# A hybrid decoder trunk on eight cores: the first chunk's linear unit moved in front of its attention, and the rotary's half exchange given to ScalarE

**Trace summary.** How to read it: one execution, slowest core, us unless ns; L and a number is a source line. 1 busy time by engine, 2 the same in 40 slices (tenths; PEclk the granted TensorE clock), 3 DMA queues, 4 the chain that set the end, 5 groups by cost and what they waited for, 6 DMA issues and landing times.

```text
span 1368.2 us, 26970 instructions; the slowest of 8 cores (1357.8 to 1368.2 us)
## 1 busy us (share of the span) xinstructions
PE 1103.8 (81%) x8362; PEld 506.3 (37%) x8496; DVE 941.2 (69%) x1242; ACT 899.9 (66%) x1447; POOL 590.4 (43%) x556
## 2 busy tenths in 40 slices
PE   2676877887887768688888888988888889877797
PEld 1323333343444425324334344343343433432243
DVE  3780354535555224379999998998999999988833
ACT  2343345436455233398898898988988989889833
POOL 2000053043152222265565565555655655555556
PEclk9998999999998879699999999999999999998799
DMA  9942251061050480610010010100200200040023
GB/s 206 183 72 52 62 175 33 24 198 56 20 177 17 126 180 16 154 24 10 1 32 2 1 32 2 24 10 1 32 2 1 33 1 1 2 160 26 1 93 154
DMA packets 58233, 82.02 MB, mean 60 GB/s; under 512 B 15568, under 2 KB 44496, under 8 KB 58096
## 3 DMA queue, kind: packets, MB, share of 16 engines
q1 hardware_dynamic: 40640, 61.06, 14.6%
q0 software_dynamic: 17456, 19.24, 9.5%
HBM read 70.04 MB, written 20.45 MB: 66 GB/s over the span
## 4 chain that ended last, share of the span: by engine, by line
PE 34%; ACT 18%; DVE 18%; issue 16%; POOL 5%; SPq 4%; DMA 4%; ACTq 1%; DVEq 0%; another core or an unknown queue 0%; POOLq 0%
PE ps L668 7%; DVE arena L1392 6%; PE ps L837 5%; ACT arena L1138 4%; ACT ps L1153 4%; ACT arena L1147 4%; PE ps L830 4%; SPq L465 4%; DVE arena L1248 3%; PE ps L924 2%; PE ps L936 2%; PE ps L913 2%; PE ps L890 2%; PE ps L787 2%; POOL arena L643 2%
## 5 line engine op out<-in xcount | busy, mean ns | idle before, releaser
L623 POOL TENSOR_TENSOR arena<-arena 128x512 f32<-128x512 f32 (+1 forms) x296 | 373.7, 1263 | 320.8 <-DVE arena L1382 243.2
L1392 DVE TENSOR_TENSOR arena<-arena,ps 128x1024 bf16<-128x1024 f32 (+1 forms) x296 | 355.5, 1201 | 16.4 <-ACT ps L1153 14.7
L1138 ACT ACTIVATE arena<-ps 128x1024 f32<-128x1024 f32 x288 | 292.7, 1016 | 1.0 <-PE ps L896 1.0
L1382 DVE SCALAR_TENSOR_TENSOR arena<-arena 128x512 f32<-128x512 f32 (+1 forms) x296 | 229.5, 775 | 43.0 <-ACT arena L1138 37.7
L1153 ACT ACTIVATE ps<-ps 128x512 f32<-128x512 f32 (+1 forms) x296 | 170.9, 577 | 81.0 <-PE ps L913 36.2
L837 PE MATMUL ps<-arena 128*128 128x512 bf16 (+1 forms) x814 | 200.8, 370 | 19.2 <-DMA arena<-w 9.1
L668 PE MATMUL ps<-arena 128*128 128x512 bf16 (+3 forms) x830 | 176.5, 362 | 35.8 <-ACT arena L1060 16.6
L1147 ACT ACTIVATE arena<-arena 128x512 bf16<-128x512 f32 x288 | 178.9, 621 | 0.1
L936 PE MATMUL ps<-arena 128*64 128x256 bf16 x1152 | 133.2, 291 | 26.4 <-DVE arena L1392 19.0
L668 PEld LDWEIGHTS ps<-arena 128*128 128x128 bf16 x840 | 84.7, 103 | 118.4 <-issue 58.6
L890 PE MATMUL ps<-arena 64*128 64x256 bf16 x1152 | 116.5, 282 | 8.0 <-issue 2.0
(11 more groups left out here) (129 smaller groups left out, 1381.9 us busy)
## 6 DMA issues: line engine op xcount, KB each, us to landing
arena<-x SPq DMA_DIRECT2D x32, 512.0 KB, 5.7
arena<-w POOLq DMA_DIRECT2D x13, 1024.0 KB, 15.6
hd<-arena SPq DMA_DIRECT2D x17, 512.0 KB, 3.0
arena<-hd SPq DMA_DIRECT2D x16, 512.0 KB, 9.8
out<-arena SPq DMA_DIRECT2D x16, 512.0 KB, 2.7
arena<-arena SPq DMA_DIRECT2D x32, 135.0 KB, 3.1
arena<-wout POOLq DMA_DIRECT2D x2, 2048.0 KB, 26.4
x1d<-arena SPq DMA_DIRECT2D x12, 256.0 KB, 2.9
```

The lines of the kernel that those rows point to most:

```text
L623: e.tensor_tensor(out=sx[g % 2][0:p, :, 0:w], in0=e_sb[g % 4][0:p, :, 0, 0:w], in1=e_sb[g % 4][0:p, :, 1, 0:w], op=ALU.add).then_inc(s_s, 1)
L1138: e.activation(out=e_sb[g % 4], in_=zs.rearrange('p (s r q) -> p s r q', s=2, r=2), func=AF.Exp).then_inc(s_e, 1)
L1382: e.scalar_tensor_tensor(out=eb[0:p, :, 1, 0:w], in0=eb[0:p, :, 0, 0:w], scalar=1.0, in1=eb[0:p, :, 1, 0:w], op0=ALU.add, op1=ALU.mult).th ...
L1392: e.tensor_tensor(out=out, in0=e_sb[g % 4][0:p, :, :, 0:w], in1=X.unsqueeze(2).to_broadcast([p, 2, 2, w]), op=ALU.mult).then_inc(s_a, 1)
```

**Timings so far.**

| what | value |
|---|---|
| time, median of 3 runs | 1370.36 us (1369.84 to 1370.57) |
| the profiled execution: its time / its span | 1369.83 us / 1368.2 us |
| spans of the eight cores | 1357.8 to 1368.2 us |
| busy: TensorE, VectorE, ScalarE, GpSimd | 1103.8, 941.2, 899.9, 590.4 us |
| granted clock of TensorE, slowest core, mean | 0.936 |

**Computes.**

```python
def swa_conv_mixer(h, pos, ...):                       # layer 0
    q, k, v, g_a, glu_in, g_b = _split(h @ w_in, AB_SPLITS)
    q, k = apply_rope(q, pos), apply_rope(k, pos)      # halves of 32 of each head change places
    a = sliding_window_sink_attention(q, k, v, sinks) * jax.nn.silu(g_a)
    u = glu_in[..., :512] * jax.nn.sigmoid(glu_in[..., 512:])
    c = jax.nn.silu(layer_norm(causal_depthwise_conv(u, conv_w, conv_b), ln_g, ln_b))
    c = (c @ w_pw2) * jax.nn.silu(g_b)
    return jnp.concatenate([a, c], axis=-1) @ w_out

# layer 1: stick-breaking attention, gated; both layers: h = h + rms_norm(mixer(rms_norm(h)))
```

**Change tried.** The eight projections of the first chunk's linear unit move to slots 10 to 17, in front of `ga`; the attention starts at slot 22, with the second chunk's k, v and q among its slots. The weights are loaded in that order, and the tanh of the first chunk goes to `og`. For chunks 0 and 1 ScalarE copies the four groups of 32 partitions, exchanged, out of PSUM; VectorE then does two products and a subtraction on 128 partitions. Chunks 2 to 4 keep the old rotary.

```diff
@@ -23,7 +23,7 @@
 
 C_K, C_V, C_Q, C_GLU, C_GA, C_GB = 0, 1, 2, 6, 14, 18
 
-W0_PARTS = [(0, 2), (2, 6), (14, 18), (6, 10), (10, 14), (18, 22)]
+W0_PARTS = [(0, 2), (2, 6), (6, 10), (10, 14), (14, 18), (18, 22)]
 K_ID, K_TRI, K_COMP, K_ONES, K_ONE, K_ID32 = 0, 128, 256, 384, 512, 576
 K_SBM = 608
 LT = T - PAD
@@ -88,7 +88,7 @@
     return PAD if c == 0 else 0
 
 
-ATT0 = 14
+ATT0 = 22
 
 
 def slot_conv(c):
@@ -173,7 +173,7 @@
 def nslots(it):
 
     if it < 0:
-        return 32
+        return 34
     return slot_out(it) + 2 * CH[it][1] if it < NCH else 11
 
 
@@ -184,12 +184,12 @@
     kvq = [('k', 0), ('V', 0)] + [('q', i) for i in range(4)]
     units = [(x, i) for i in range(4) for x in 'ba']
     if it < 0:
-        for t, item in enumerate([('T', b) for b in range(4)] + kvq + [('ga', i) for i in range(4)] + kvq):
+        for t, item in enumerate([('T', b) for b in range(4)] + kvq + units + [('ga', i) for i in range(4)]):
             slots[t].append(item)
         for k in range(4):
-            slots[10 + k].append(('T', 4 + k))
-        for t, item in enumerate(units):
-            slots[ATT0 + 8 + t].append(item)
+            slots[11 + 2 * k].append(('T', 4 + k))
+        for t, item in zip([0, 1, 3, 5, 7, 9], kvq):
+            slots[ATT0 + t].append(item)
     elif it < NCH - 1:
         if it == 0:
             for i in range(4):
@@ -339,7 +339,7 @@
 
         xfirst = [xin[0], xin[1], hres[1], hres[2]] + [xsecond[:, i, :] for i in range(4)]
         ptmp = [A.f32(512) for _ in range(2)]
-        ths = [ptmp[0]] + [og] * (NCH - 1)
+        th = og
         xs1 = [A.bf16(D) for _ in range(2)]
         x1s = [A.bf16(D) for _ in range(2)]
         junk = A.bf16(D)
@@ -395,6 +395,7 @@
 
         s_pk, s_pv, s_pq, s_pb, s_pa, s_pga, s_pgb = (sem('s_pk'), sem('s_pv'), sem('s_pq'), sem('s_pb'), sem('s_pa'),
                                                       sem('s_pga'), sem('s_pgb'))
+        s_turn = sem('s_turn')
         s_rope, s_radd, s_v, s_th, s_u, s_halo, s_ga, s_gb = (sem('s_rope'), sem('s_radd'), sem('s_v'), sem('s_th'), sem('s_u'),
                                                               sem('s_halo'), sem('s_ga'), sem('s_gb'))
 
@@ -1043,8 +1044,20 @@
                 e.activation(out=cact[:, i, 0:n], in_=zn[i % 2][:, 0:n], func=AF.Silu, scale=vecs[:, V_LNG + i:V_LNG + i + 1],
                              bias=vecs[:, V_LNB + i:V_LNB + i + 1]).then_inc(s_cact, 1)
 
+            def turn(c, r, bk):
+
+                n = dims(c)[3] - dims(c)[2]
+                ac.wait_ge(s_pk if r == 0 else s_pq, c + 1 if r == 0 else 4 * c + r)
+                ac.wait_ge(s_radd, 5 * c + r)
+                for q in range(4):
+                    src = 32 * (q ^ 1)
+                    m_ = e.activation(out=ropeB[32 * q:32 * q + 32, 0:n], in_=bank(bk)[src:src + 32, 0:n], func=AF.Copy)
+                m_.then_inc(s_turn, 1)
+
             def main_work(it, s, kind, i):
                 c = main_chunk(it, s, kind)
+                if kind in 'kq' and c < 2:
+                    turn(c, 0 if kind == 'k' else i + 1, MAIN_BANK[it, s, kind, i])
                 if kind not in ('V', 'b', 'ga', 'gb'):
                     return
                 b0, nb, lo, nt = dims(c)
@@ -1057,7 +1070,7 @@
                     ac.wait_ge(s_pb, 4 * c + i + 1)
                     ac.wait_ge(s_u, 4 * c + i)
                     ac.wait_ge(s_mixa, b0)
-                    e.activation(out=ths[c][:, 0:nt - lo], in_=bank(bk)[:, 0:nt - lo], func=AF.Tanh, scale=0.5).then_inc(s_th, 1)
+                    e.activation(out=th[:, 0:nt - lo], in_=bank(bk)[:, 0:nt - lo], func=AF.Tanh, scale=0.5).then_inc(s_th, 1)
                 elif kind == 'ga':
                     ac.wait_ge(s_pga, 4 * c + i + 1)
                     ac.wait_ge(s_og, b0)
@@ -1203,7 +1216,7 @@
                 dv.wait_ge(s_av, n + 1)
                 dv.wait_ge(s_esink, 1)
                 dv.wait_ge(s_mixa, n)
-                dv.wait_ge(s_u, 4 * (c + 1) if c else 0)
+                dv.wait_ge(s_u, 4 * (c + 1))
                 dv.wait_ge(s_ga, 4 * c + 4)
                 e.tensor_tensor(out=den[:, 0:4 * w].rearrange('p (i q) -> p i q', i=4),
                                 in0=bank(7)[:, 0:4 * w].rearrange('p (i q) -> p i q', i=4),
@@ -1242,18 +1255,23 @@
                 dv.wait_ge(d_cs, 16 * (c + 1))
                 dv.wait_ge(s_radd, 5 * c + r)
                 dv.wait_ge(s_cact, 4 * (c - 1) if c >= 2 else 0)
+                if c < 2:
+
+                    dv.wait_ge(s_turn, 5 * c + r + 1)
+                    dv.wait_ge(s_zk, 1)
+                    e.tensor_tensor(out=ropeA[:, 0:n], in0=bank(bk)[:, 0:n], in1=cs[:, 0, lo:lo + n], op=ALU.mult)
+                    e.tensor_tensor(out=ropeB[:, 0:n], in0=ropeB[:, 0:n], in1=cs[:, 1, lo:lo + n], op=ALU.mult).then_inc(s_rope, 1)
+                    dv.wait_ge(s_rope, 5 * c + r + 1)
+
+                    dst = kT[:, 512 * c + lo:512 * c + lo + n] if r == 0 else qTs[c][:, r - 1, lo:lo + n]
+                    e.tensor_tensor(out=dst, in0=ropeA[:, 0:n], in1=ropeB[:, 0:n], op=ALU.subtract).then_inc(s_radd, 1)
+                    return
                 e.tensor_tensor(out=ropeA[:, 0:n], in0=bank(bk)[:, 0:n], in1=cs[:, 0, lo:lo + n], op=ALU.mult)
                 for q in range(4):
                     src = 32 * (q ^ 1)
                     m_ = e.tensor_tensor(out=ropeB[32 * q:32 * q + 32, 0:n], in0=bank(bk)[src:src + 32, 0:n],
                                          in1=cs[src:src + 32, 1, lo:lo + n], op=ALU.mult)
                 m_.then_inc(s_rope, 1)
-                if c < 2:
-
-                    dv.wait_ge(s_rope, 5 * c + r + 1)
-                    dv.wait_ge(s_zk, 1)
-                    dst = kT[:, 512 * c + lo:512 * c + lo + n] if r == 0 else qTs[c][:, r - 1, lo:lo + n]
-                    e.tensor_tensor(out=dst, in0=ropeA[:, 0:n], in1=ropeB[:, 0:n], op=ALU.add).then_inc(s_radd, 1)
 
             def gained(dst, bk, gcol):
                 return e.tensor_tensor(out=dst, in0=bankbf(bk).rearrange('p (k n) -> p k n', k=8),
@@ -1298,7 +1316,7 @@
                     dv.wait_ge(s_pa, 4 * c + i + 1)
                     dv.wait_ge(s_th, 4 * c + i + 1)
                     dv.wait_ge(s_halo, c + 1)
-                    e.scalar_tensor_tensor(out=ubuf[:, i, 30:30 + n], in0=ths[c][:, 0:n], scalar=1.0, in1=bank(bk)[:, 0:n],
+                    e.scalar_tensor_tensor(out=ubuf[:, i, 30:30 + n], in0=th[:, 0:n], scalar=1.0, in1=bank(bk)[:, 0:n],
                                            op0=ALU.add, op1=ALU.mult).then_inc(s_u, 1)
                 elif kind == 'P':
                     evict(0, i, bk)
```

**After the run.** Faster: a run takes 0.84% less time than it did.

The changed kernel takes 1359.21 us (median of 4 runs, 1358.31 to 1359.95) against 1370.46 us; the ratio is 0.9916, 95% interval 0.9900 to 0.9932, by which the gain is some 11.5 us. In some runs the cores of one die show a lower granted clock and the time is a few per cent longer: the medians here are over all runs, the ratios leave such runs out.

The account below looks back on a forecast made before the run. Up to the first convolution TensorE was taken to wait, not to be short of work. Copies -13.3, first group -1.3, first-chunk rotary +3 sum to -11.6 us: 1358.8 us, range 1351 to 1366 us.

Parts of the forecast that it names:

- The exposed copies: Before the first convolution: TensorE's 13.28 us idle for the copies into the stack goes whole, hidden under attention and second-chunk projections.
- The shorter first group: First convolution's first group, 2.86 us behind the idle, should run at the next group's 1.54 us: another 1.3 us saved.
- The first chunk's rotary: Each goes from 3.4 to 3.7 us plus perhaps 0.3 us engine handover; five put the linear unit off by about 3 us.
- The second chunk's rotary at no net change: Second chunk: 4.5 us against 4.1, interleaved with ScalarE's exponentials; VectorE relieved, projections spread over ten slots, so no net change.
- what is won ahead of the first convolution reaches the end: Everything after the first convolution only starts earlier, so the -11.6 us should reach the kernel's end.
- The way to the other side: Ten turns, 22 us of ScalarE time, all ahead of tanh and exponentials TensorE awaits: about 1378 us; slower given 0.07.

**Why the prediction was right in its time and wrong in several of its terms.**

**The main cause.** The gain comes from the new order, in which the first chunk's linear unit stands ahead of its attention: with the order alone, and the rotary left to VectorE, the kernel took 1350.68 us, ratio 0.9841. ScalarE's turn, the copies that exchange the halves, gives part of that back: with it the new order takes 1359.21 us, ratio 0.9916, and put into the old order by itself it makes the kernel slower, 1379.14 us, ratio 1.0057. By these ratios the order is worth 22 us without the turn and 19 us with it (0.0159 and 0.0141 of 1370), and the turn costs 8 us in the old order and 10 us in the new; by the intervals the figures are good to some 4 us.

**The exposed copies: right.** The forecast took the 13.28 us that TensorE waited for the shifted copies as nearly the whole gain of the order, hidden under the attention. After the change no DMA is waited for there. With SyncE made to start the copies only once the attention's last exponential was written, TensorE waited 11.45 us again and the kernel took 1370.69 us, ratio 1.0001: hiding the copies is worth the 11.5 us between this and the changed kernel. The wait was mostly issue: sixteen DMAs took SyncE 10.43 us, 0.65 us each. The Trainium skill, "DMA: Bandwidth & Descriptors", section "Issuing engines are not separate DMA queues", says that the time to initiate a DMA is usually small relative to the DMA itself. For one copy that is 0.65 us here against a median of 2.3 us from issue to landing. For the series this trace differs: the sixteen issues come one after the other and are the larger part of the wait, and the measurement decides. Whether issuing from a second engine would have shortened it was not tried.

**The order beyond the copies: missed.** The forecast gave the order nothing else. Of two kernels that both have the turn and exposed copies, the one in the new order took ratio 1.0001 and the one in the old order 1.0057, so about 7.7 us belong to the order apart from the copies; 1.9 us of that is the shorter wait (11.45 against 13.37 us). In the old order the second chunk's projections stand in six consecutive slots and wait for one another's rotary; in the new one they are spread over ten. The old order also has the linear unit's tanh among the attention's exponentials, with four table loads of 1.28 us on ScalarE between 92 and 108 us in the kernel before, where the changed kernel has none between 77.4 us and the convolution. Neither was tried by itself, so the cause of these 7.7 us stays open.

**The shorter first group: wrong.** The forecast counted 1.3 us because the convolution's first group would no longer run slowly behind an idle TensorE. It took 2.86 us as before, on seven of the eight cores. TensorE's granted clock is in the windows of the changed kernel (third-last column) around the start of the convolution:

```profile
104.90:109.50 4.60, 1.25 (x8) 0.21 (x4) 1.98 (x4) 3.47 (x5) 0.00 (x0) 0.81 0.00 2
109.50:115.00 5.50, 5.50 (x46) 2.23 (x48) 2.58 (x4) 2.34 (x4) 0.00 (x0) 0.54 0.28 95
115.00:120.00 5.00, 5.00 (x77) 2.54 (x73) 0.00 (x0) 3.40 (x6) 0.00 (x0) 1.00 0.01 3
```

The 13.3 us wait is gone, but TensorE was busy for only 1.25 of the 4.60 us ahead of the convolution, waiting for the last exponential, and the convolution starts mostly at the lower level, 1.2 GHz (0.54 of full clock on average). In the new order without the turn the first group took 1.65 us on the slowest core (1.54 to 2.86 us over the eight, 2.0 us in the mean), and the clock granted there over the convolution's first 4.6 us was 0.96. So the shorter time is there to be had, but removing the DMA wait alone did not bring it.

**The first chunk's rotary: right in kind, somewhat large.** The forecast put the linear unit off by 3 us, five times the difference between 3.7 us with some 0.3 us for the handover between engines and 3.4 us. Before, one rotary followed another every 3.70 us, not 3.4 (41.18 to 44.88 us), as its steps have gaps too; after, every 3.95 us (41.89 to 45.84 us), as forecast: that makes five times 0.25 us. In the runs, the kernel with the turn in the first chunk only starts the convolution 2.3 us later than the one without any turn (104.2 against 101.9 us), and the second chunk's first projection is late by as much (76.2 against 73.9 us, means of the eight cores); what makes the rest of the 2.3 us was not tried. In time, ratio 0.9857 against 0.9841 with overlapping intervals, the two can't be told apart.

**The second chunk's rotary at no net change: the step that failed.** VectorE's relief was set against ScalarE's load as if both lay on the path alike. They don't: four copies of 0.59 us stand ahead of exponentials whose scores are ready, and TensorE waits for those exponentials: 8.8 us from the second chunk's first projection to the convolution, against 1.7 us in the new order without the turn. There VectorE is busy for 23.1 of the 25 us from 75 to 100 us, and that costs TensorE one wait of 3.5 us and one of 0.5 us. With the turn kept out of the second chunk alone the kernel took 1351.76 us, ratio 0.9857, some 8 us better. Moving the q copies of the second chunk behind the next exponentials took the first two of these waits from 3.07 and 2.00 us down to 0.8 and 0.45 us and the start of the convolution forward by 3.5 us, but 3.1 us came back as a wait for ScalarE's reading of the convolution, and the time, ratio 0.9901, can't be told from the changed kernel's. ScalarE had been idle for 3.7 us before that reading, waiting for VectorE's work behind the late rotary. So in either place the copies cost by what stands behind them: the exponentials where they come first, VectorE's rotary and what follows it where they come later. That the 11.8 us of added ScalarE work cost anything by their amount is not shown.

**The sum.** The forecast of -11.6 us met -11.5 us by luck, because two errors cancel: the order was worth 19 to 22 us and not the 14.6 us given for the copies and the first group, and the turn cost 8 to 10 us and not 3. That what is won ahead of the first convolution reaches the end was right: its start moved by 11.2 us (mean of the cores), the time by 11.5 us. The way to the other side that the forecast named, the turn's 22 us all ahead of exponentials and tanh, is a real mechanism of which 8 to 10 us show.

**What to carry to other kernels.**

When a change bundles two ideas, price and run each alone: here one gained 19 to 22 us and the other cost 8 to 10, and the bundle's time matched the forecast all the same. Work moved to an engine with more idle time is not free if that engine's in-order queue holds what the bottleneck waits for next; read the lines that would stand behind the new instructions, not the busy shares. A series of small transfers that one engine issues is best started where a whole stage of other work lies between it and its reader.

**What the runs showed of the hardware.**

A ScalarE copy of 32 partitions costs as much as one of all 128: 589 ns for 32x512 here, 595 ns for an eviction of 128x512 in the kernel before. From 495 ns at 400 columns to 589 at 512 it is 0.84 ns a column. The Trainium skill, "ScalarE: Activation LUTs", section "Step-by-step: what each stage is for", gives one element per cycle and lane, 0.833 ns; the trace agrees.

Copies inside SBUF slow down beside a stream of weights. In the changed kernel the sixteen copies run while the last weights are still arriving, and the median time from issue to landing is 9.8 us (first fence), against 2.3 us in the kernel before (second fence), where they start after the weights have arrived. The changed kernel with its copies held back until after the weights has 2.3 us again, so it is the moment and not the kernel:

```profile
arena<-arena SPq DMA_DIRECT2D x16, 107.0 KB, 9.8
```

```profile
arena<-arena SPq DMA_DIRECT2D x16, 107.0 KB, 2.3
```

They are hidden all the same: TensorE waits for none of them.
